# One PSUM bank for attention outputs with both halves copied by ScalarE, two weight strips loaded early, and splits moved across a stage boundary

### What does this kernel compute?

```python
for i in range(DEPTH):
    a = _rmsnorm(h, mix_norm_g[i])
    if i % 2 == 0:
        mix = _nsa_mixer(a, nsa_w_in[j], nsa_gate_b[j], ..., nsa_w_out[j], slopes)
    else:
        mix = _stick_breaking_mixer(a, sb_w_in[j], sb_w_out[j])
    h = h + mix
    h = h + _swiglu(_rmsnorm(h, ffn_norm_g[i]), ffn_w1[i], ffn_w3[i], ffn_w2[i])
return _rmsnorm(h, final_norm_g)
# in the NSA mixer, for each block of queries:
return gc[0] * o_c + gc[1] * o_s + gc[2] * o_w      # then o @ w_out
```

### What was edited?

In attention, units' turns alternate between banks 4 and 5 as before, all other turns use bank 7 with semaphores of their own, and outputs use bank 6 alone. ScalarE copies both the high and the low half of an output out of PSUM at the start of the step, GpSimd adds them a step later (VectorE added the low half from PSUM before). TensorE makes both turns of a segment's first step ahead of its products. Weight strips 2 and 3 are loaded while attention runs. In the middle stage the order of banks is new and strip s from 4 on lands in place (s-2) mod 6; the last key and value splits on VectorE and the split and sum of the last squares move to the start of the next stage, where a load of the Sigmoid table is placed and `keys_scaled(1)` comes earlier.

```diff
@@ recent_attention
     def turn_psum(key):
-        return m.PS[:, 4 + TURN[key] % 2, :]
+        return m.PS[:, 4 + TURN[key] % 2 if key[0] == "unit" else 7, :]
     def out_psum(s):
-        return m.PS[:, 6 + s % 2, :]
+        return m.PS[:, 6, :]
...
+            for s in range(2):
+                sp.wait_ge(weights_lo, s + 1)
+                sp.dma_start(m.W32[:, s, :, :], strip_of(w_out, s + 2)).then_inc(w_loaded[s], 16)
...
             def keep_high(s):
                 act.wait_ge(summed, NPAIRS * (s // 3) + SEGMENTS[s % 3][1])
-                for dst, hi, lo in drains(s):
-                    last = nc.scalar.copy(dst, hi)
+                if s >= 2:
+                    act.wait_ge(drained, s - 1)
+                for par, (dst, hi, lo) in enumerate(drains(s)):
+                    nc.scalar.copy(dst, hi)
+                    last = nc.scalar.copy(low_output(s, par, dst), lo)
                 last.then_inc(o_high, 1)
...
             for v in STEPS:
+                if segment_end(v) is not None:
+                    keep_high(segment_end(v))
                 if 1 <= v <= TOTAL:
                     exponentials(v - 1)
                 if 0 <= v - TURN_LAG < TOTAL:
                     for k in range(2):
                         probs_high(v - TURN_LAG, k)
-                if segment_end(v) is not None:
-                    keep_high(segment_end(v))
                 extra(v)
...
+            def add_low(s):                       # GpSimd
+                pool.wait_ge(o_high, s + 1)
...
+                nc.gpsimd.tensor_tensor(both, both, low, ALU.add).then_inc(drained, 1)
+                pool.wait_ge(drained, s + 1)
...
-            def add_low(s):                       # VectorE
-
-                dve.wait_ge(o_high, s + 1)
-                for dst, hi, lo in drains(s):
-                    last = nc.vector.tensor_tensor(dst, dst, lo, ALU.add)
-                last.then_inc(drained, 1)
...
             def begin_pair(p):                    # TensorE
-                if opens and s >= 2:
-
-                    pe.wait_ge(drained, s - 1)
+                if opens and s:
+
+                    pe.wait_ge(o_high, s)
...
+                first_of_segment = busy and not second and segment_of(p)[1]
+                if first_of_segment and v - TURN_LAG < TOTAL:
+                    turn(v - TURN_LAG, 0)
+                    turn(v - TURN_LAG, 1)
@@ recent_middle
-MIDDLE_BANKS = (0, 1, 2, 3, 5, 6)
+MIDDLE_BANKS = (1, 3, 5, 6, 0, 2)
+def landing_place(s):
+    return s if s < 2 else (s - 2) % LANDINGS
...
-            for s in range(2, SPLIT):
-                if s >= LANDINGS:
+            for s in range(4, SPLIT):
+                if s >= LANDINGS + 2:
...
-                if not last_down:
+                if s + 2 + (s > KT) < N:
                     split_low(s + 2 + (s > KT))
...
                 if s >= N_MIDDLE:
-                    pe.wait_ge(drained, N_MIDDLE - 1)
+                    pe.wait_ge(drained, N_MIDDLE - (4, 5)[s - N_MIDDLE])
@@ recent_stick_and_tail
+            nc.scalar.copy(total_hi, summed).then_inc(total_split, 1)
             query_piece_high(2)
+            query_piece_high(3)
+            act.wait_ge(total_summed, 1)
             nc.scalar.activation(log[:], m.PS[:, END_BANK_VALUES, 0:n], ACT.Ln, bias=m.eps[:, 0:1],
...
+            act.wait_ge(one, 3)
+            nc.scalar.activation(keep[:, 0, 0:1], m.eps[:, 0:1], ACT.Sigmoid)
...
+            nc.vector.tensor_tensor(total_lo, summed, total_hi.bitcast(F32), ALU.subtract).then_inc(total_split, 1)
             query_piece_low(2)
...
             for k in range(4, KT):
                 query_piece_low(k)
+                if k in (4, 6):
+                    early_split_low(k // 2)
...
             def queries():                        # TensorE
                 for k in range(KT):
+                    if k == 2:
+                        pe.wait_ge(total_split, 2)
+                        nc.tensor.matmul(m.PS[:, END_BANK_VALUES, 0:n], m.ones[:], total_hi, start=True, stop=False)
+                        nc.tensor.matmul(m.PS[:, END_BANK_VALUES, 0:n], m.ones[:], total_lo, start=False,
+                                         stop=True).then_inc(total_summed, 1)
```

More of the change, by code:

```diff
@@ L1733, in __init__ @@
         self.gate_packed = put("gatepacked", [P, BRANCHES, HEADS // 2])
-        assert o <= m.big
+        self.low_outputs = put("lowoutputs", [P, 2, 2 * P])
+        assert o <= m.big, (o, m.big)
         self.comp0 = at(f"rcompa{tag}", m.big + 4 * t, [P, 10, NCP])
@@ L2550, in turn_order @@
 def turn_order():
-    order = []
+    units, others = [], []
     for v in range(-1, GROUPS * NU + TURN_LAG):
         if 0 <= v - TURN_LAG:
-            order += [("unit", v - TURN_LAG, 0), ("unit", v - TURN_LAG, 1)]
-        order += [step for step in extra_steps("pe", v) if step[0] in ("fold", "comp_turn", "mask_turn")]
-    return {step: n for n, step in enumerate(order)}
+            units += [("unit", v - TURN_LAG, 0), ("unit", v - TURN_LAG, 1)]
+        others += [step for step in extra_steps("pe", v) if step[0] in ("fold", "comp_turn", "mask_turn")]
+    return {step: n for steps in (units, others) for n, step in enumerate(steps)}
 def ring_order():
@@ L2594, in recent_attention @@
         "drained", "rankin", "chain", "scaled", "compprob", "compgated",
-        "poolchain", "weightshigh", "weightslow", "outshigh", "outslow")
+        "otherturned", "otherfreed", "poolchain", "weightshigh", "weightslow", "outshigh", "outslow")
     def unit(v):
@@ L2639, in drains, with low_output @@
         yield from output_drains(m, *divmod(s, 3), out_psum(s))
+    def low_output(s, par, dst):
+        rows = slice(HD * par, HD * par + HD)
+        return buf.low_outputs[rows, s % 2, 0:dst.shape[1] * dst.shape[2]].rearrange("p (a n) -> p a n", a=dst.shape[1])
     with nc.Block() as block:
@@ L2682, in comp_turned @@
                 key = ("comp_turn", g, part)
-                act.wait_ge(turned, TURN[key] + 1)
+                act.wait_ge(other_turned, TURN[key] + 1)
                 if g >= 2 and not part:
@@ L2815, in keys_low @@
                 pool.wait_ge(k_low, 4 * g + 2 * (1 - b) + half + 1)
+            def add_low(s):
+                pool.wait_ge(o_high, s + 1)
+                g, k = divmod(s, 3)
+                if k == 1:
+                    both = m.proj[:, 2 * g:2 * g + 2, RECENT.start:RECENT.start + BLK]
+                    low = buf.low_outputs[:, s % 2, 0:2 * BLK].rearrange("p (j n) -> p j n", j=2)
+                else:
+                    both = m.proj[:, 2 * g + k // 2, 6 * P:8 * P]
+                    low = buf.low_outputs[:, s % 2, 0:2 * P]
+                nc.gpsimd.tensor_tensor(both, both, low, ALU.add).then_inc(drained, 1)
+                pool.wait_ge(drained, s + 1)
             def next_ext(g):
@@ L2829, in _ @@
             next_ext(1)
-            for v in range(-1, TOTAL + 2):
-                if v >= 2:
+            for v in range(-1, TOTAL + VALUE_LAG + 3):
+                if 2 <= v < TOTAL + 2:
                     scale(v - 2)
+                if v >= 1 and segment_end(v - 1) is not None:
+                    add_low(segment_end(v - 1))
                 for name, *rest in extra_steps("pool", v):
@@ L2864, in comp_biased @@
                 if g:
-                    dve.wait_ge(turned, TURN["comp_turn", g - 1, 1] + 1)
+                    dve.wait_ge(other_turned, TURN["comp_turn", g - 1, 1] + 1)
                 dve.wait_ge(comp_scored, g + 1)
@@ L2880, in importance @@
                 key = ("fold", g)
-                dve.wait_ge(turned, TURN[key] + 1)
-                nc.vector.tensor_copy(buf.summed[:, 2, :], turn_psum(key)[:, 0:NCP]).then_inc(freed, 1)
-                dve.wait_ge(freed, TURN[key] + 1)
+                dve.wait_ge(other_turned, TURN[key] + 1)
+                nc.vector.tensor_copy(buf.summed[:, 2, :], turn_psum(key)[:, 0:NCP]).then_inc(other_freed, 1)
+                dve.wait_ge(other_freed, TURN[key] + 1)
                 add_to_importance(nc, buf, buf.forced, link)
@@ L2887, in rank @@
                 if g >= 2:
-                    dve.wait_ge(turned, TURN["mask_turn", g - 1] + 1)
+                    dve.wait_ge(other_turned, TURN["mask_turn", g - 1] + 1)
                 choose_blocks(nc, buf, link).then_inc(rank_in, 1)
@@ L2899, in mask_keep @@
                 nc.vector.tensor_copy(dst[:, :, 3 * P:5 * P], psum[:, 0:2 * P].unsqueeze(1).broadcast_to(
-                    [NBLK, 2, 2 * P])).then_inc(freed, 1)
+                    [NBLK, 2, 2 * P])).then_inc(other_freed, 1)
             def comp_turned(g, part):
@@ L2981, in turn_free @@
             def turn_free(key):
-                if TURN[key] >= 2:
+                if key[0] != "unit":
+                    if TURN[key]:
+                        pe.wait_ge(other_freed, TURN[key])
+                elif TURN[key] >= 2:
                     pe.wait_ge(freed, TURN[key] - 1)
@@ L2999, in fold @@
```

(59 more changed lines are left out.)

28 lines of the change are left out of this document (11 added, 17 removed).

### What did one profiled run look like?

The page is one execution under the profiler, slowest core; times in us unless marked ns, Lnnn a source line. Parts: engine busy times, 40 slices in busy tenths (PEclk is TensorE's granted clock), DMA queues, the critical chain, the costliest instruction groups (busy, mean ns, idle before and its releaser), DMA issues. The chain is left out here.

```text
span 927.1 us, 14842 instructions; the slowest of 8 cores (920.5 to 927.1 us)
## 1 busy us (share of the span) xinstructions
PE 864.5 (93%) x5573; PEld 790.7 (85%) x5573; DVE 645.4 (70%) x1050; ACT 534.1 (58%) x896; POOL 170.3 (18%) x206
## 2 busy tenths in 40 slices
PE   5999999998989989899699999999998999989995
PEld 4878898997979889788699999999997889767774
DVE  4663543565978979898375565556668789888885
ACT  5552623336788787887355433433556755577674
POOL 1000000205465564634070000000001100100000
PEclk9999999996999999999799999999999999999998
DMA  9132323232000000000555567655440465279993
GB/s 247 53 76 69 114 77 108 61 83 61 1 9 1 1 10 1 1 2 1 182 154 166 162 214 243 204 147 178 129 132 24 150 235 206 70 242 325 314 315 125
DMA packets 44720, 113.40 MB, mean 122 GB/s; under 512 B 5716, under 2 KB 6648, under 8 KB 44640
## 3 DMA queue, kind: packets, MB, share of 16 engines
q1 hardware_dynamic: 43280, 110.52, 38.4%
q0 software_dynamic: 1072, 1.69, 0.9%
q10 hardware_dynamic: 288, 0.15, 0.1%
HBM read 111.83 MB, written 0.52 MB: 121 GB/s over the span
## 5 line engine op out<-in xcount | busy, mean ns | idle before, releaser
L147 PE MATMUL PS<-XH,WHI 128*128 128x512 f32 (+3 forms) x340 | 104.6, 345 | 4.1 <-DVE XL L2172 2.5
L3437 PE MATMUL PS<-XH,XL 128*128 128x296 f32 x472 | 105.8, 299 | 1.8 <-issue 1.8
L147 PE MATMUL PS<-XH,WLO 128*128 128x512 f32 (+3 forms) x340 | 102.4, 339 | 0.0
L147 PE MATMUL PS<-XL,WHI 128*128 128x512 f32 (+3 forms) x340 | 102.1, 338 | 0.0
L329 ACT CAST WHI<-W 128x1024 fp32r<-128x1024 f32 (+1 forms) x37 | 38.3, 1034 | 98.3 <-PE PS L147 69.4
L2924 DVE TENSOR_TENSOR rppr<-PS,rppr 128x384 fp32r<-128x384 f32 (+2 forms) x160 | 84.5, 558 | 14.1 <-ACT rppr L2709 13.0
L2709 ACT CAST rppr<-PS 128x384 fp32r<-128x384 f32 (+2 forms) x160 | 74.2, 485 | 31.9 <-PE PS L3055 30.1
L2912 DVE TENSOR_REDUCE rnmr<-PS 128x1 f32<-128x640 f32 (+3 forms) x80 | 76.7, 959 | 11.9 <-PE PS L3044 11.0
L3437 PE MATMUL PS<-XL 128*128 128x296 f32 x280 | 83.7, 299 | 0.0
L3437 PEld LDWEIGHTS PS<-XH,XL 128*128 128x128 f32 x472 | 78.9, 188 | 2.5 <-issue 2.0
L3055 PE MATMUL PS<-ident,rtr 128*128 128x128 f32 x388 | 66.5, 283 | 7.4 <-DVE rppr L2924 4.6
(11 more groups left out here) (529 smaller groups left out, 2348.1 us busy)
## 6 DMA issues: line engine op xcount, KB each, us to landing
lstridedr<-tail_w SPq DMA_DIRECT2D x69, 512.0 KB, 10.7
W<-w SPq DMA_DIRECT2D x20, 512.0 KB, 4.1
W<-nsa_in SPq DMA_DIRECT2D x17, 512.0 KB, 4.2
W<-sb_in SPq DMA_DIRECT2D x14, 512.0 KB, 4.3
mland2r<-w SPq DMA_DIRECT2D x10, 512.0 KB, 4.0
mland3r<-w SPq DMA_DIRECT2D x10, 512.0 KB, 4.1
mland4r<-w SPq DMA_DIRECT2D x10, 512.0 KB, 3.9
mland5r<-w SPq DMA_DIRECT2D x10, 512.0 KB, 4.0
```

Of the source, the lines that this page charges most:

```text
L147: last = nc.tensor.matmul(out[:, span.psum(part)], w[:, k, :], x[:, k, part], start=(k == 0 and w is whi and x is xh), stop=(k == n - 1 an ...
L3437: last = nc.tensor.matmul(bank(s), w, x[:, k, cols], start=(k == 0 and n_ == 0), stop=(k == depth(s) - 1 and n_ == 2))
```

### How long did it take before?

| what | value |
|---|---|
| median of 3 runs | 928.7 us (927.68 to 929.08) |
| the profiled execution's own time | 928.61 us |
| its span, slowest core | 927.1 us |
| spans of the 8 cores | 920.5 to 927.1 us |
| TensorE busy | 864.5 us (93%) |
| VectorE / ScalarE / GpSimd busy | 645.4 / 534.1 / 170.3 us |

### Did it help?

The kernel now needs 1.2% less time.

The changed kernel takes 916.96 us (median of 4 runs, 916.34 to 917.51) against 928.70 us before (3 runs); the ratio is 0.9876 with an interval of 0.9856 to 0.9895. Disturbed executions, in which some cores show a lower granted clock throughout and the time is some per cent longer (one run of before at 942.55 us, for example), are left out of all medians here, and of the last two experiments, where six of the eight cores had a mean granted clock of 0.904 to 0.945, only the stages of cores 0 and 1 are read. The cores' spans are 908.1 to 915.0 us, after 920.5 to 927.1 us.

What follows compares the result with a forecast made beforehand. TensorE was taken to bound the kernel, busy for 864.5 of 927.1 us. Gains of 5.5 + 1.5 + 2 + 2 = 11 from 928.7 gave 917.7, say 917.5 us, range 911 to 924.

Steps and rivals of the forecast that it cites:

- The handover: From attention to the projection: early loads of strips 2 and 3 cut TensorE's gap, -5.5 us, and clock loss, -1.5 us.
- The entry to the stick-breaking stage: At the keys: new banks remove a 1.8 us wait, a weight split and two matmuls on ones move away, -2 us.
- The giving back: Ahead of query piece 2: a copy and subtraction return some of the stick-breaking entry's gain; no size given.
- Attention: In attention: VectorE loses 8.2 us of adds, other transposes leave shared banks; net -2 us, the least certain term.
- The opening of a segment: In attention: each of 11 segments opens after four copies, about 1.5 us, which scores and both turns should cover.
- The rival: In attention: 11 segment ends delay exponentials 1.5 us each, 16.5 us lost against 9 gained, 936 us; slower had chance 0.06.

Runs made afterwards that it cites:

- the last two experiments: Changed kernel with VectorE's two pair-1 weight splits moved to the middle stage's end, and the changed kernel again beside it: medians 954.77 and 954.79 us.

### Why was the prediction right?

The time was forecast as 917.5 us and came out at 916.96. The main cause of the outcome is the early load of weight strips 2 and 3. Before, TensorE stood for 6.28 us at the start of the output projection on the slowest core, because the split of one attention-output tile was queued behind a strip whose load was only issued behind the barrier. With the early loads as the only change, the middle stage fell from 262.4 to 256.3 us and the kernel took 920.18 us; with those loads alone put back into the changed kernel, the middle stage grew from 253.6 to 260.1 us and the kernel took 923.21 us. Step by step:

- **The handover, forecast -5.5 us of idle time and -1.5 us of clock.** Right. The gap went from 6.28 to 0.69 us (0.8 was forecast), and the first part of the middle stage became 6.6 us shorter. The forecast was read off the slowest core; over the eight cores the gap before was 4.50 to 6.28 us, 5.45 in the median. The clock is seen in the rows too: the granted clock from 430 to 460 us is 0.87 before and 1.00 after, and the first matmul behind the gap takes 0.62 us before and 0.41 after. The Trainium skill, page "TensorE: Matmul & The Clock Gate", Part 1, says that "the default state is throttled, and activity releases the throttle"; the trace agrees, the clock was low behind the gap and high where there was none.
- **The entry to the stick-breaking stage, forecast -2 us, with "some" given back.** This is a step that was mis-sized. Up to the first query product it is -2.1 us, but not as forecast. New banks were to remove a wait of 1.8 us; 0.93 us of it stayed, now behind the low half of the last input tile. The rest of the 2.1 us is the two matmuls on ones, which moved to the next stage and were not saved, and the clock, which had fallen here on four of the eight cores before (11.1 us for this stretch against 10.2 on the others, 8.6 in the changed kernel). The giving back, which had no number in the sum, is +2.2 us: the query products spread from 10.8 to 13.1 us. The forecast looked for it in the copy and subtraction ahead of query piece 2. It lies mainly in VectorE's queue: two weight splits of 1.22 us each now stand between the query pieces, and TensorE waits for the pieces. With only these two splits moved to the end of the middle stage the products spread over 11.5 us (two cores). The whole term is therefore about 0, not -2.
- **Attention, forecast -2 us net.** Right in sign, but twice the size: -4.1 us. The forecast put the gain partly down to the 8.2 us of adds taken from VectorE. The runs show otherwise. With the adds back on VectorE, attention was shorter still (232.4 against 234.8 us). With the old division of PSUM and all else as changed it took 246.9 us. So the division gives the gain: it removes 10.6 us of waits of the compressed branch's and the mask's transposes, which shared two banks with the units and stood behind VectorE's reads. The copies by ScalarE and adds by GpSimd cost 2.4 us of it. What the early turns in a segment's first step gave was not separated: all these runs have them, the kernel before does not.
- **The opening of a segment, forecast as covered by scores and turns.** Not quite: TensorE waits 5.4 us in 6 places for the low-half copies, 1.2 us at the longest.
- **The rival, 936 us, in which each segment end delays the exponentials by 1.5 us and TensorE loses all of it.** Its mechanism is real, and it is the cost just named; its size was too large. Against the kernel with the adds on VectorE, where ScalarE makes two copies and not four, TensorE loses 0.30 to 0.63 us at each of twelve such places, 5.3 us, and gets 3.0 us back, mostly at the output bank. With the banks shared, the scores' wait for exponentials grows to 8.6 us (2.4 before) and the kernel takes 928.32 us.
- **The clock in attention, which has no term in the forecast.** It moves single cores by several us: the cores of one kernel differ by 3.8 us in attention before and by 5.3 us in the changed kernel, largely by how long the clock was low. The medians of before and changed stand at the same granted clock of 0.98, so the -4.1 us are not made by it.

So the total is right in part by luck, because two mis-sized terms cancel: about 2 us too much at the queries, about 2 us too little in attention. The large term was sized well since it could be read off one gap: the time the load landed, and the operations queued behind it.

One thing holds the new scheme's cost in place. GpSimd adds from a copy in SBUF that ScalarE must make first, 7.3 us of copies more. The Trainium skill, page "Trainium Kernel Development and Optimization", Key Constraints, says that GpSimd cannot access PSUM; no run here tries it.

### What carries over to other kernels?

At a barrier between stages, look at what the first loads of the new stage are waited for by: a load issued one stage earlier, into a place that is already free, was worth about 6 us here, more than the rest of the change brought together. A short operation with its input ready can stand behind such a load in an engine's queue and stop the busiest engine: here a copy of 0.43 us.

Give rare users of a PSUM ring a bank of their own before moving work between engines. Here the moved work cost attention 2.4 us with the division and 8.0 us without it, although it took 8.2 us of work from VectorE, the engine that TensorE waited for most.

Work that is moved out of one critical stretch has to be placed again. Count what the new place's queue is feeding: two splits of 1.22 us gave back about 1.6 of the 2.1 us gained.

### What did the hardware show unexpectedly?

The same instruction of VectorE took twice as long when GpSimd worked beside it. The timeline of the changed kernel, core 3, at the end of the middle stage; L3410 is a VectorE operation with both inputs in SBUF, L3353 GpSimd's add:

```profile
685.94 1.17 DVE L3410 SCALAR_TENSOR_TENSOR XL<-H,gains,XH 128x296 fp32r<-128x296 f32 x1
685.95 0.83 POOL L3353 TENSOR_TENSOR mroomr<-mroomr 128x296 f32<-128x296 f32 x1 [2.27 <-ACT mroomr L3298]
...
688.59 0.53 DVE L3410 SCALAR_TENSOR_TENSOR XL<-H,gains,XH 128x296 fp32r<-128x296 f32 x1 [0.61 <-ACT XH L3292]
```

1.17 us beside GpSimd, 0.53 us alone, the same shape. A weight split of VectorE that overlapped GpSimd's add took 1.84 us in the run with the moved splits, 1.22 us otherwise, and GpSimd's add, which began together with another split, took 1.89 us there instead of 0.83. The Trainium skill, page "SBUF — State Buffer", section "Who interferes with whom", says that a VectorE instruction with two SBUF inputs contends with a GpSimd instruction that reads SBUF, and that one with at most one SBUF input does not, outside VectorE's 2-port modes. The trace agrees on both: the operation with one input in PSUM, `mroomr<-PS,mroomr`, takes 0.46 us beside GpSimd's add and 0.45 us alone. The 1.17 us are less than the two lengths after each other (0.53 and 0.83 us), so the trace does not show that one simply waited for the other to end.

The 512 KB loads issued together at the start of the middle stage landed 6.8 us after their issue (the first of six) and 9.5 us (the last), in the kernel before, where such a load later in that stage takes about 4 us in the median. The rows give what was loaded, the number of loads, their size and the median us from issue to landing; the first two are at the handover, the last one is from the whole kernel:

```profile
mland2r<-nsa_out SPq DMA_DIRECT2D x1, 512.0 KB, 6.8
mland5r<-nsa_out SPq DMA_DIRECT2D x1, 512.0 KB, 9.5
...
mland2r<-w SPq DMA_DIRECT2D x10, 512.0 KB, 4.0
```

Whoever takes the 4 us for the first loads behind a barrier puts the wait too low.
